# The first chunk's key and value products: contraction block as the outer loop, over four products in four PSUM banks

### What does this kernel compute?

```python
h = rmsnorm(x, p['g_mix'])
z = h @ p['w_in']                       # (T, 1024) @ (1024, IN_WIDTH), float32
cq, ckv, kpe, rq, rk, rv, rg, sq, sk, sv = jnp.split(z, IN_SPLIT_POINTS, axis=-1)
...
ckv = rmsnorm(ckv, p['g_kv_lora'])      # latent key of 128 columns
kpe = rope(kpe[:, :, None, :], pos)[:, :, 0, :]
rk = rope(rk.reshape(B, T, RET_HEADS, RET_DK), pos) * RET_SCALE
# then attention of three kinds, w_out, memory attention, ConvFFN, final rmsnorm
```

### What does the change do?

For the first chunk the two lat and the two val products are computed together: the block of the contraction is the outer loop, and each block goes to the four products in their four banks. The weights of lat and val are loaded, rounded and split one block of each at a time, in that order; the gains are loaded ahead of the other constants. The sk products of the first chunk go to two banks that were free until then. In the first chunk values are copied ahead of the next chunk's rounding, and the next chunk's splitting stands ahead of the rotation of keys. Each half of a sum of squares is two additions in place of one reduction, in all chunks. Four of the 16 warm-up matmuls are left out.

```diff
--- before.py
+++ after.py
@@ -65,7 +65,7 @@
 LAT_W, VAL_W, SK_W = KVL + ROPE + RH * HD, (RH + SH) * HD, SH * HD
 GROUP_W = (LAT_W, VAL_W, SK_W)
-GROUP_PIECES = (4, 4, 1)
+GROUP_PIECES = (8, 8, 2)
 
 PRODUCTS = []
@@ -75,7 +75,26 @@
 
-N_WARM = 16
+N_WARM = 12
+
+FIRST = TILES[0]
+SK_BANK = (5, 7)
+
+def bank_of(n):
+    kind, j, b = PRODUCTS[n]
+    return SK_BANK[b] if kind == "sk" and j == 0 else n % 4
+
+def bank_read_before(n):
+    return max((i for i in range(n) if bank_of(i) == bank_of(n)), default=None)
+
+def split_place(g, kb):
+    return 2 * kb + g if g < 2 else 2 * KB + kb
 
 def x_pieces(j, h):
@@ -437,10 +456,12 @@
             return t % 2 if t < NS - 2 else 2 + t - (NS - 2)
 
+        gains_in = sem("gains_in")
         consts_in, tables_in, ident_in, query_w_in, ret_in, cache_in = (
             sem(n) for n in ("consts_in", "tables_in", "ident_in", "query_w_in", "ret_in", "cache_in"))
         x_loaded = [[sem(f"x_loaded{s}{h}") for h in range(2)] for s in range(2)]
-        g_loaded = [[sem(f"g_loaded{g}{k}") for k in range(GROUP_PIECES[g])] for g in range(3)]
+        lat_val_loaded = [sem(f"lat_val_loaded{k}") for k in range(KB)]
+        g_loaded = [lat_val_loaded, lat_val_loaded, [sem(f"sk_w_loaded{k}") for k in range(GROUP_PIECES[2])]]
         slot_in = [sem(f"slot_in{s}") for s in range(N_SLOT)]
         m_loaded, mw_loaded, mem_cache_in = sem("m_loaded"), [sem("mk_w_loaded"), sem("mv_w_loaded")], sem("mem_cache_in")
         stored = sem("stored")
@@ -554,18 +575,18 @@
                         sp.dma_start(slots[slot_of(b)][:], io["wstream"][b]).then_inc(slot_in[signal_of(b)], 16)
             load_x0(0)
-            sp.dma_start(consts[:], io["consts"]).then_inc(consts_in, 16)
-            load_group(0, 0)
-            for k in range(1, 4):
-                load_x0(k)
-                load_group(0, k)
-            load_group(1, 0)
-            load_group(1, 1)
+            sp.dma_start(consts[:, 0:KB], io["consts"][:, 0:KB]).then_inc(gains_in, 16)
+            for k in range(4):
+                if k:
+                    load_x0(k)
+                for kb in (2 * k, 2 * k + 1):
+                    load_group(0, kb)
+                    load_group(1, kb)
+            sp.dma_start(consts[:, KB:], io["consts"][:, KB:]).then_inc(consts_in, 16)
+            for k in range(GROUP_PIECES[2]):
+                load_group(2, k)
             for dst, src in ((cos_k, "cos_k"), (sin_k, "sin_k"), (gkv, "gkv")):
                 sp.dma_start(dst[:], io[src]).then_inc(tables_in, 16)
-            load_group(1, 2)
-            load_group(1, 3)
-            load_group(2, 0)
             sp.wait_ge(x_rounded, 4)
             sp.wait_ge(x_squared, 4)
@@ -677,10 +698,11 @@
                                    const("k_decay", RH * t, RH, slice(0, m)).unsqueeze(2).to_broadcast([m, RH, HD]),
                                    ALU.mult).then_inc(kd_ready, 1)
-            pool.wait_ge(consts_in, 16)
             for j in range(NCHK):
                 for h in range(2):
                     square_x(j, h)
+                if j == 1:
+                    pool.wait_ge(consts_in, 16)
                 if j:
                     for t in TILES[j - 1]:
                         decayed_keys(t)
@@ -741,7 +763,7 @@
         def _(act):
             def round_group(g, kb):
                 n = KB // GROUP_PIECES[g]
-                act.wait_ge(g_loaded[g][kb // n], 16)
+                act.wait_ge(g_loaded[g][kb // n], 32 if g < 2 else 16)
                 act.activation(g_hi[g][:, kb], g_raw[g][:, kb], ACT.Copy, scale=const("g_mix", kb)).then_inc(g_rounded, 1)
             def round_x(j, h):
...
@@ -817,19 +839,20 @@
             warm_table(ACT.Sqrt)
             for k in range(4):
                 round_x0(k)
-                act.wait_ge(consts_in, 16)
-                round_group(0, 2 * k)
-                round_group(0, 2 * k + 1)
+                act.wait_ge(gains_in, 16)
+                for kb in (2 * k, 2 * k + 1):
+                    round_group(0, kb)
+                    round_group(1, kb)
             for kb in range(KB):
-                round_group(1, kb)
+                round_group(2, kb)
             for j in range(NCHK):
                 root_stats(j)
                 for n in products("lat", j):
                     copy_latent(n)
+                root_latent(j)
                 if j == 0:
-                    for kb in range(KB):
-                        round_group(2, kb)
-                root_latent(j)
+                    for n in products("val", j):
+                        copy_values(n)
                 if j + 1 < NCHK:
                     for h in range(2):
                         round_x(j + 1, h)
@@ -841,8 +864,9 @@
                     last.then_inc(xg_ready, 1)
                     act.wait_ge(m_loaded, 16)
                     act.activation(m_hi[:], m_raw[:], ACT.Copy).then_inc(m_rounded, 1)
-                for n in products("val", j):
-                    copy_values(n)
+                if j:
+                    for n in products("val", j):
+                        copy_values(n)
                 if j:
                     copy_turned(j - 1)
@@ -1056,7 +1080,7 @@
             dve.memset(ones[:], 1.0).then_inc(setup_done, 1)
             def split_group(g, kb):
-                dve.wait_ge(g_rounded, KB * g + kb + 1)
+                dve.wait_ge(g_rounded, split_place(g, kb) + 1)
                 dve.scalar_tensor_tensor(g_lo[g][:, kb], g_raw[g][:, kb], const("g_mix", kb), g_hi[g][:, kb].bitcast(F32),
                                          ALU.mult, ALU.subtract).then_inc(g_split, 1)
@@ -1085,8 +1109,10 @@
                 dve.wait_ge(x_squared, x_pieces(j, h))
                 if j:
                     dve.wait_ge(sq_summed, j)
-                dve.tensor_reduce(sq_half[:, h, 0:w], square[n % 2][:, :, 0:w].rearrange("p k n -> p n k"), AX.X,
-                                  ALU.add).then_inc(sq_reduced, 1)
+                sq = square[n % 2]
+                own_v(dve.tensor_tensor(sq[:, 0:2, 0:w], sq[:, 0:2, 0:w], sq[:, 2:4, 0:w], ALU.add))
+                own_v.settle()
+                dve.tensor_tensor(sq_half[:, h, 0:w], sq[:, 0, 0:w], sq[:, 1, 0:w], ALU.add).then_inc(sq_reduced, 1)
             def sum_x(j):
                 w = CW[j]
...
@@ -1179,34 +1205,40 @@
             def products(kind, j):
                 return [n for n, (k, c, _) in enumerate(PRODUCTS) if k == kind and c == j]
-            dve.wait_ge(consts_in, 16)
+            dve.wait_ge(gains_in, 16)
             for k in range(4):
-                split_group(0, 2 * k)
                 split_x0(k)
-                split_group(0, 2 * k + 1)
-            for h in range(2):
-                reduce_x(0, h)
+                for kb in (2 * k, 2 * k + 1):
+                    split_group(0, kb)
+                    split_group(1, kb)
+                if k == 1:
+                    reduce_x(0, 0)
+            reduce_x(0, 1)
             sum_x(0)
             for kb in range(KB):
-                split_group(1, kb)
+                split_group(2, kb)
             def reduce_memory(h):
                 dve.wait_ge(m_squared, h + 1)
                 dve.tensor_reduce(m_half[h], square[0][:, :, 0:MEM].rearrange("p k n -> p n k"), AX.X,
                                   ALU.add).then_inc(m_reduced, 1)
             for j in range(NCHK):
+                if j == 0:
+                    dve.wait_ge(consts_in, 16)
                 invert_stats(j)
+                if j == 0:
+                    for h in range(2):
+                        split_x(1, h)
                 for n in products("lat", j):
                     rotate_keys(n)
                 if j == NCHK - 1:
                     reduce_memory(0)
-                if j == 0:
-                    for kb in range(KB):
-                        split_group(2, kb)
                 norm_latent(j)
                 if j + 1 < NCHK:
                     for h in range(2):
-                        split_x(j + 1, h)
+                        if j:
+                            split_x(j + 1, h)
                         reduce_x(j + 1, h)
                     sum_x(j + 1)
                 else:
@@ -1472,28 +1504,40 @@
                     mm = pe.matmul(out, l, r_, start=first and k == 0, stop=last and k == 2)
                 return mm
+            def first_products():
+                hi, lo = x_hi[0], x_lo[0]
+                for kb in range(KB):
+                    if kb % 2 == 0:
+                        pe.wait_ge(x_split, kb // 2 + 1)
+                    for g in range(2):
+                        pe.wait_ge(g_split, split_place(g, kb) + 1)
+                        for t in FIRST:
+                            mm = thirds(bank[2 * g + t][:, 0:GROUP_W[g]], g_hi[g][:, kb], g_lo[g][:, kb], hi[:, kb, tile(t)],
+                                        lo[:, kb, tile(t)], kb == 0, kb == KB - 1, "x")
+                            if kb == KB - 1:
```

(47 more changed lines are left out.)

### What does the profiler show before the change?

The page is one execution under the profiler, slowest core; times in us unless marked ns, Lnnn a source line. Parts: engine busy times, 40 slices in busy tenths (PEclk is TensorE's granted clock), DMA queues, the critical chain, the costliest instruction groups (busy, mean ns, idle before and its releaser), DMA issues.

```text
span 489.6 us, 7781 instructions; the slowest of 8 cores (484.7 to 489.6 us)
## 1 busy us (share of the span) xinstructions
PE 467.6 (96%) x3030; PEld 415.6 (85%) x3030; DVE 246.1 (50%) x562; ACT 171.7 (35%) x376; POOL 46.4 (9%) x111
## 2 busy tenths in 40 slices
PE   6899999999997999999998999989999999999995
PEld 6788999897697997665755799879999999999994
DVE  1999764938510883473646511525432333333344
ACT  3662312205200582656536333255221212221224
POOL 1130402310100000100000000000110111110102
PEclk8789999999997999999899998898888888889998
DMA  7961117020089101890002008977677667666001
GB/s 185 315 192 37 51 49 215 2 86 1 0 251 323 71 13 45 253 361 5 1 0 85 2 1 269 276 277 262 251 257 235 218 218 237 256 232 198 1 2 56
DMA packets 23276, 70.85 MB, mean 145 GB/s; under 512 B 2692, under 2 KB 7974, under 8 KB 22600
## 3 DMA queue, kind: packets, MB, share of 16 engines
q1 hardware_dynamic: 23240, 70.36, 44.2%
HBM read 67.97 MB, written 2.38 MB: 144 GB/s over the span
## 4 chain that ended last, share of the span: by engine, by line
PE 82%; DVE 9%; DMA 4%; ACT 3%; issue 1%; SPq 1%; DVEq 0%; ACTq 0%
PE scores L1472 21%; PE scores L1942 20%; PE turned L1953 7%; PE scores L1792 3%; PE scores L1639 3%; PE turned L1472 2%; PE turned L1737 2%; PE bank L1953 2%; PE scores L1565 2%; DVE g_lo L1060 2%; DMA g_raw<-w_lat 2%; DVE keep L1326 2%; DMA slot<-wstream 2%; PE bank L1757 2%; PE bank L1755 2%; PE scores L1926 1%
## 5 line engine op out<-in xcount | busy, mean ns | idle before, releaser
L1942 PE MATMUL scores<-xn,slot 128*128 128x146 f32 x704 | 101.6, 308 | 0.0
L1942 PEld LDWEIGHTS scores<-xn,slot 128*128 128x128 f32 x704 | 99.5, 209 | 0.0
L1472 PE MATMUL scores<-g_hi,x_hi 128*128 128x416 f32 (+3 forms) x144 | 56.4, 392 | 5.4 <-DVE x_lo L1079 5.4
L1038 ACT ACTIVATE conv<-ext,consts 128x146 f32<-128x146 f32 x44 | 22.3, 508 | 103.4 <-DVE ext L1434 103.4
L1472 PE MATMUL scores<-g_lo,x_hi 128*128 128x416 f32 (+3 forms) x144 | 55.1, 383 | 0.0
L1472 PE MATMUL scores<-g_hi,x_lo 128*128 128x416 f32 (+3 forms) x144 | 54.9, 381 | 0.0
L1433 DVE TENSOR_TENSOR ext<-scores,rstd_row 128x130 f32<-128x130 f32 x44 | 12.9, 294 | 82.1 <-PE scores L1942 82.1
L1953 PE MATMUL turned<-s_ffn,slot 128*128 128x146 f32 x264 | 39.1, 302 | 0.3 <-DVE s_ffn L1449 0.3
L1953 PEld LDWEIGHTS turned<-s_ffn,slot 128*128 128x128 f32 x264 | 36.8, 202 | 0.5 <-issue 0.5
L1472 PEld LDWEIGHTS scores<-g_hi,x_hi 128*128 128x128 f32 (+1 forms) x144 | 26.6, 184 | 11.4 <-DVE x_lo L1079 6.4
L1472 PEld LDWEIGHTS scores<-g_hi,x_lo 128*128 128x128 f32 (+1 forms) x144 | 26.7, 185 | 4.8
(11 more groups left out here) (327 smaller groups left out, 878.9 us busy)
## 6 DMA issues: line engine op xcount, KB each, us to landing
slot<-wstream SPq DMA_DIRECT2D x90, 512.0 KB, 5.3
g_raw<-w_val SPq DMA_DIRECT2D x4, 512.0 KB, 10.5
x_raw<-x SPq DMA_DIRECT2D x4, 512.0 KB, 11.3
mw_raw<-w_mk SPq DMA_DIRECT2D x1, 2048.0 KB, 10.3
mw_raw<-w_mv SPq DMA_DIRECT2D x1, 2048.0 KB, 14.1
g_raw<-w_lat SPq DMA_DIRECT2D x4, 416.0 KB, 8.8
x_raw<-x SPq DMA_DIRECT2D x2, 544.0 KB, 10.0
x_raw<-x SPq DMA_DIRECT2D x4, 256.0 KB, 8.5
```

Source lines behind the costliest of these rows:

```text
L1038: act.activation(conv[:, e, ab], ext[:, e, ab, 0:N], ACT.Identity, bias=const("b_conv", blk), scale=const("w_conv", 3 * blk)).then_inc(tap ...
L1472: mm = pe.matmul(out, l, r_, start=first and k == 0, stop=last and k == 2)
L1942: mm = pe.matmul(bank[2 * (m % 2) + ab][:, 0:N], w[:, kb], xn[:, kb], start=kb == 0, stop=kb == KB - 1)
```

### How long did it take before?

| | us |
|---|---|
| median of 3 runs (lowest to highest) | 492.2 (492.15 to 492.62) |
| the profiled execution | 491.38 |
| its span, slowest core (all cores) | 489.6 (484.7 to 489.6) |
| TensorE matmul busy | 467.6 (96%) |
| VectorE busy | 246.1 (50%) |
| ScalarE busy | 171.7 (35%) |
| chain that ended last, by engine | TensorE 82%, VectorE 9%, DMA 4%, ScalarE 3% |

### What did the forecast say?

Bound by TensorE's back-to-back products up to the second chunk's statistics: 29 + 3.6 + 15 = 47.6 us, 2.3 us earlier, less 1 us for clock, gains 1.3 us: 490.9 us, between 488.4 and 492.7 us.

### What happened to the run time?

Change in run time: +1.4%.

The changed kernel takes 499.07 us (median of 8 runs, 497.99 to 500.16) against 492.18 us (8 runs): 1.014 times the time before, with a 95% interval of 1.0124 to 1.0157, which is 6.9 us more. The profiled execution took 498.59 us, its slowest core (core 2) a span of 496.8 us. Ratios and intervals in this text are taken over the runs in which no die was slowed by a lower clock, so a ratio need not be the exact quotient of the two medians beside it.

What follows compares the result with a forecast made beforehand.

Steps and rivals of the forecast that it cites:

- the start of the second chunk's statistics: End of TensorE's back-to-back products, at 49.88 us before; forecast near 47.6 us, 2.3 us earlier, which sets the change's worth.
- the end of the first four products: First chunk on TensorE: start near 8 us, 18.5 us of matmuls, about 2.5 us at half clock, finish near 29 us.
- the chain from there to the second statistics: Behind the four products: 3.6 us for statistics, root and inverse, then about 15 us through copies, splits, rotations and sums.
- the price of the clock after the idle time: TensorE restarting at a lower clock after idling before the second chunk's statistics; 1 us taken off the gain.
- The cadence: First four products, about 96 matmuls: 0.17 us each at 416 columns, 0.21 us at 512, an estimated 18.5 us.
- the time at low clock and in waits: First four products on TensorE: about 2.5 us paid at half clock while weights and x arrive block by block.
- The wait of VectorE for ScalarE: Before VectorE splits the next chunk: 4 us of waiting for ScalarE's eight copies and first rounding.
- The idle time of 5 us: TensorE in front of the second chunk's statistics: idle for some 5 us in place of none.
- The way to the other side: Small loads keep TensorE at half clock until 31 us, idle gap costs 2 us of clock: 493.6 us; slower, chance 0.13.

### Why was the prediction wrong?

The prediction was a gain of 1.3 us, to 490.9 us; measured were 499.07 us, 6.9 us slower than before. It held that the change is worth what it moves the start of the second chunk's statistics (the short product of TensorE over VectorE's sums of squares). That was the right place, and it had the right chain of work in front of it. Three terms of its sum failed, all on one side: the end of the first four products, the chain from there to the second statistics, and the price of the clock after the idle time.

**The main cause.** The second chunk's statistics need VectorE's square sums, and in VectorE's program these stand behind the splitting of the next rows, the key rotation and the normalising. All this can start only when the first chunk's statistics are out, and the change puts those behind four products in place of two: 32.9 us in place of 25.1 us. Of these 7.8 us, 5.7 us reach the first latent copy (36.84 us in place of 31.14 us), since before the change VectorE split weights until 29.2 us ahead of the inverse. TensorE has less work left for that time, so it comes to the second statistics early, stands idle for 4.8 us and starts again at half clock. The start moved from 49.7 to 53.65 us (3.9 us), and the work behind it took 8.3 us in place of 5.4 us (2.9 us): 6.85 us of the 6.9 measured. That this wait is the cause was shown by moving the sums alone ahead of the splitting and the rotation: with the four products as late as in the changed kernel, the time was then 471.5 us where the kernel before the change took 472.6 us on the same chip (ratio 0.9971), and the changed kernel is 1.0135 to 1.014 of the time before. Putting back only the place of the splits, behind the rotation, gave 473.8 us (1.0022).

**End of the four products: forecast 29 us, measured 33.1 us.** This is the largest mis-sized term, 4.1 us. TensorE started at 8.96 us in place of 8. The cadence was read too low: dividing a stretch of 6.8 us by its 39 matmuls gave 0.17 us, but six of the 39 were the short matmuls of the statistics. The starts in the timeline before are 0.188 us apart for 416 columns and 0.23 us for 512, so 48 of each are 20.1 us and not 18.5. And the time at low clock and in waits was 4.0 us (33.1 - 9.0 - 20.1) and not 2.5: the granted clock was 0.51 until 12 us, 1.00 until 19 us, and then 0.81 from 22 to 34 us. Why it stood at 0.81 is open; the kernel before had 0.81 from 30 to 34 us as well, and on the slowest core of every trace from the two other chips it was 1.00 from 22 to 31 us. The four products did end before they did in the old order, where their last matmul started at 37.7 us. In the prediction's own sum this term alone turns 2.3 us gained at the second statistics into 1.8 us lost; but since the kernel with only the sums moved ahead was no slower than before, with its products as late, the late end costs through the sums that stand behind it.

**The chain behind the first statistics.** Forecast were 3.6 us to the first latent copy and 15 us from there to the end of the sums. Measured were 3.8 and 16.8 us (36.8 to 53.6 us). The wait of VectorE for ScalarE was right (4.4 us, about 4 forecast). What was missing is one addition of the sums that took 2.00 us in place of 0.43, on all eight cores. A GpSimd square of the third chunk was released by the first half of these sums, and ran from 50.58 us. Its rows came earlier than before: their load waits for the first chunk's last product, which ended near 39.7 us in place of 45.2 us. Before the change the squares still waited for the rows when the sums were done (until 51.48 us on the slowest core), so only now do they meet the sums. Moved ahead, where no square ran, each of the two additions took 0.43 us or less on the slowest core. The Trainium skill, "SBUF — State Buffer", section "Who interferes with whom", says that a VectorE instruction with two SBUF inputs contends with a GpSimd instruction that reads SBUF; the trace agrees, by these 2.00 us beside 0.43.

**The idle time and the clock.** The idle time of 5 us was forecast and 4.8 us measured (3.7 to 6.4 us over the cores). Its price was set at 1 us; it was 2.9 us in the trace. With twelve matmuls of ones in the wait, the stage took 5.5 us in place of 8.1 on 14 of 16 cores in two traces. The program was then 1.7 us faster than the changed kernel on the same chip (477.7 against 479.4 us), but the intervals overlap, so that the clock's share is shown in the stage and not in the program's time.

**The sum.** 4.1 us for the products, 2.0 us for the chain behind them and 1.9 us for the clock are 8.0 of the 8.2 us between 490.9 and 499.1. The way to the other side that the prediction named was loads in small pieces that keep TensorE at half clock until 31 us, and 2 us of clock lost after the gap. It had the clock right and too small. The loads were not what cost: the half clock ended at 12 us, from 12 us on TensorE waited once for split weights, for 0.57 us, and the last value weights were being rounded at 24.9 us, earlier than the 26.3 us of before.

**What stays open.** How the 6.9 us divide between the place of the splits and the later first statistics: each was tried alone, but they share the same wait, so their parts can't be added. With the first statistics put ahead of the last contraction block, the kernel took 478.6 us, 1.0118 of the time before, which can't be told from the changed kernel. The other parts of the change (fewer warm-up matmuls, two additions in place of a reduction, other banks, values copied earlier) were not tried alone.

### What carries over to other kernels?

When an engine's work is brought forward, write down what it must wait for next, and on which engine's program that stands: the gain ends at the first result that the other engine makes in fixed order. Here sums that take 2.7 us undisturbed, with their inputs ready since 35.3 us, stood behind 12.6 us (36.8 to 49.4 us) of waiting, splitting, rotating and normalising that they did not need. Put such a sum where its engine waits anyway; and count an idle gap of TensorE twice, once as the gap and once as the work behind it, which here ran at half clock.

### What did the runs show of the hardware?

After a gap of 2.66 us without a matmul (39.9 to 42.5 us in the changed kernel) TensorE's granted clock was already at the lower level, 0.52 from 42.5 to 46 us, and matmuls of 416 columns started 0.35 us apart in place of 0.19. Filling the later wait so that 1.2 to 2.4 us of it stayed idle left 14 of 16 cores in two traces at full speed. The two that fell to half clock had been idle for 2.13 and 2.14 us, and another that had been idle for 2.35 us did not fall, so the length of the gap alone did not decide it.

GpSimd's squares stretched single VectorE operations that started while a square ran, however short: 0.43 us to 2.00 us for 256 columns, and 0.16 us to 1.90 us for two columns. An addition of 512 columns that started 0.16 us ahead of the square (50.42 and 50.58 us) kept its 0.68 us.
